# Stick-breaking attention in units of two neighbouring keys, in a two-layer hybrid trunk

**Profile.** One profiled execution on the slowest core, in us unless ns is written; L12 is line 12 of the kernel. 1 busy time (PEld: TensorE's weight loads), 2 busy tenths in 40 slices (PEclk: granted clock), 3 DMA queues, 4 the chain that ended last, 5 costly groups with the idle time before them and its releaser, 6 DMA issues.

```text
span 2376.8 us, 37695 instructions; the slowest of 8 cores (2356.4 to 2376.8 us)
## 1 busy us (share of the span) xinstructions
PE 2021.1 (85%) x9560; PEld 814.6 (34%) x9560; DVE 1573.8 (66%) x2422; ACT 1526.9 (64%) x2189; POOL 472.2 (20%) x497
## 2 busy tenths in 40 slices
PE   2769878988789988799888988899778998889898
PEld 1325332443224422234433533334222342223343
DVE  1757776588644878555886677758875487754583
ACT  1454775557776688894445467665768659889351
POOL 0010341012310023300241022211231101221032
PEclk9769998999899988899999999999998999889899
DMA  8628987744456434366676533344222351112443
GB/s 199 153 54 181 222 170 165 211 124 125 99 138 177 146 98 116 84 165 190 158 168 164 182 107 98 101 139 170 89 68 86 102 195 65 59 37 68 142 142 116
DMA packets 107052, 313.24 MB, mean 132 GB/s; under 512 B 12320, under 2 KB 13344, under 8 KB 106272
## 3 DMA queue, kind: packets, MB, share of 16 engines
q1 hardware_dynamic: 95904, 261.54, 34.2%
q0 software_dynamic: 10944, 49.29, 13.8%
HBM read 318.64 MB, written 66.06 MB: 162 GB/s over the span
## 4 chain that ended last, share of the span: by engine, by line
PE 50%; ACT 20%; DVE 13%; issue 13%; DMA 2%; POOL 1%; ACTq 1%; DVEq 0%; SPq 0%; POOLq 0%
PE ps L870 13%; PE ps L883 8%; PE ps L741 5%; PE ps L851 5%; ACT e L1001 4%; ACT sp L1016 4%; PE ps L730 4%; ACT L900 3%; PE ps L799 3%; ACT f L1007 3%; DVE acc L1234 3%; PE ps L790 2%; DVE e L1202 2%; PE ps L778 2%; DVE f L1211 2%
## 5 line engine op out<-in xcount | busy, mean ns | idle before, releaser
L870 PE MATMUL ps<-hT,W 128*128 128x512 bf16 x2816 | 680.1, 396 | 99.7 <-DVE G L1279 70.6
L870 PEld LDWEIGHTS ps<-hT,W 128*128 128x128 bf16 x2816 | 270.4, 101 | 467.1 <-issue 200.1
L1001 ACT ACTIVATE e<-ps 128x1024 bf16<-128x1024 f32 (+2 forms) x320 | 285.4, 892 | 160.6 <-PE ps L783 83.1
L1016 ACT ACTIVATE sp<-e 128x1024 f16<-128x1024 bf16 (+2 forms) x320 | 297.2, 929 | 141.8 <-DVE e L1202 132.2
L1202 DVE TENSOR_SCALAR e<-e 128x1024 bf16<-128x1024 bf16 (+2 forms) x320 | 171.4, 536 | 297.3 <-ACT e L1001 296.9
L1234 DVE SCALAR_TENSOR_TENSOR acc<-hc,pv,acc 128x512 f32<-128x512 f32 x480 | 365.2, 800 | 0.1
L883 PE MATMUL ps<-actb,W 128*128 128x512 bf16 x1408 | 354.7, 395 | 0.9 <-POOL actb L646 0.9
L1007 ACT ACTIVATE f<-ps 128x1024 bf16<-128x1024 f32 (+2 forms) x320 | 286.1, 894 | 30.6 <-PE ps L799 28.7
L1211 DVE TENSOR_TENSOR f<-e,f 128x1024 bf16<-128x1024 bf16 (+2 forms) x320 | 216.2, 676 | 107.7 <-ACT f L1007 105.1
L646 POOL TENSOR_TENSOR actb<-G,V 128x1024 bf16<-128x1024 f32 x88 | 208.0, 2381 | 328.2 <-ACT G L1102 325.9
L799 PE MATMUL ps<-sp,chs 128*128 128x512 f16 (+3 forms) x640 | 183.3, 370 | 86.6 <-ACT sp L1016 85.4
(11 more groups left out here) (108 smaller groups left out, 2082.1 us busy)
## 6 DMA issues: line engine op xcount, KB each, us to landing
W<-wb SPq DMA_DIRECT2D x252, 512.0 KB, 3.7
W<-wb SPq DMA_DIRECT2D x112, 352.0 KB, 3.1
xr<-xs SPq DMA_DIRECT2D x96, 256.0 KB, 3.6
W<-w POOLq DMA_DIRECT2D x36, 512.0 KB, 10.0
xr<-x SPq DMA_DIRECT2D x72, 256.0 KB, 4.5
wb<-W SPq DMA_DIRECT2D x36, 512.0 KB, 9.8
wb<-w POOLq DMA_DIRECT2D x36, 512.0 KB, 7.2
xs<-X SPq DMA_DIRECT2D x32, 256.0 KB, 5.0
```

Of the source, the lines that this page charges most:

```text
L870: ins = e.matmul(ps[:, b, :], lhsT=wt[:, 256 * kk + c:256 * kk + c + 128], rhs=hT2[:, kk, :], start=kk == 0, stop=kk == 7)
L1001: e.activation(out=ee[g % 3][:, :, c0:512], in_=ps[:, 0:2, c0:512], func=AF.Exp).then_inc(sm["e1"], 1)
L1016: e.activation(out=sp[g % 2][:, :, c0:512], in_=ee[g % 3][:, :, c0:512], func=AF.Ln, bias=1.0).then_inc(sm["ln"], 1)
```

**Starting point.**

- Median of 3 runs: 2377.56 us
- The profiled execution: 2378.37 us; span 2376.8 us (slowest core), cores 2356.4 to 2376.8 us
- Mean granted TensorE clock, die 0 / die 1: 0.931 / 0.931
- Busy, share of the span: TensorE 85%, VectorE 66%, ScalarE 64%, GpSimd 20%
- Chain that ended last, by engine: TensorE 50%, ScalarE 20%, VectorE 13%, issue 13%
- Busy in 1029 to 1108 us (down steps, then projections): TensorE 77.85, VectorE 38.49, ScalarE 58.08, GpSimd 5.03 us
- Busy in 871 to 950 us (up steps with 36 slots in 44): TensorE 63.55, VectorE 62.18, ScalarE 64.58, GpSimd 26.84 us

**Task.**

```python
# x: (8, 2048, 1024), 2 layers; per layer
p = rmsnorm(x) @ w_in                        # conv 256+256, sgu 256+256, q k v 512 each
y_a = silu(layernorm(causal_dwconv(a_val * sigmoid(a_gate), width 31)))
y_b = chunked_sgu(b_u, b_v)
# y_c: 8 heads of 64, stick breaking, strictly causal
z = q @ k.T * 64 ** -0.5
log_1m_beta = where(mask, -softplus(z), 0)
log_a = -softplus(-z) + cumsum(log_1m_beta, reverse=True) - log_1m_beta
y_c = where(mask, exp(log_a), 0) @ v
x = x + (concat(_rms(y_a), _rms(y_b), _rms(y_c)) * g_out) @ w_out
up = causal_dwconv(rmsnorm(x) @ w_up, width 3); gate, val = split(up)
x = x + (silu(gate) * val) @ w_down          # d_ff 2816
```

**Modification.** Two neighbouring keys (2m, 2m+1) are one pair, and a unit is 128 pairs: the keys of a 256-key block are stored even ones first, then odd ones, for k and v alike. With e0 and e1 the clamped exponentials of the pair, (1+e0)(1+e1) = 1 + mm with u1 = (e0+1)*e1, mm = e0 + u1. One ln(1+mm) per pair goes into the running sum, f = exp(-sum), and the pair's weights are e0*f and u1*f. The order in a window: `sa` 2u has z and exp of the even keys, A*V of unit u-2 and the logarithm of unit u-1; `sa` 2u+1 has the running sum and its exponential of unit u-1 ahead of z and exp of the odd keys. The step `sb` is gone; the logarithm is in `sa`. The diagonal's steps are 256 wide in place of 128. Twelve blocks of tile 1's projection are moved among the slots of tile 0, and TensorE no longer waits for all constants at the start.

```diff
-CLAMP = 2.35e17
+CLAMP = 3.58e9
     def slot_steps(i, n, fill=()):
         add("sa", i, n)
+        if n % 2:
+            add("mu", i, n)
+            add("cl", i, n)
         for f in fill:
             add(*f)
-        add("mu", i, n)
...
-                add("sb", a, done_s)
...
+        elif 6 <= n < 18:
+            add("inb", 1, n - 2)
+            add("ev", 1, n - 2)
...
-    ee = [alloc("e%d" % k, [128, 2, 512], BF16) for k in range(3)]
+    ee = [alloc("e%d" % k, [128, 2, 2, 512], BF16) for k in range(2)]
...
 # GpSimd
+                elif k == "cl" and s[2] < NSLOT[i]:
+                    g = UBASE[i] + s[2] // 2
...
+                    e.wait_ge(sm["uu"], g + 1)
+                    e.wait_ge(sm["su"], max(g - 1, 0))
+                    e.wait_ge(sm["sr"], rests(g - 1))
+                    e.tensor_tensor(out=mm[g % 2][:, :, c0:512], in0=ee[g % 2][:, 0, :, c0:512],
+                                    in1=ee[g % 2][:, 1, :, c0:512], op=ALU.add).then_inc(sm["mp"], 1)
 # TensorE
+                    if par == 1 and u >= 1:
...
+                        e.wait_ge(sm["ln"], g)
+                        for h in range(2):
+                            ins = e.matmul(ps[:, 2 + h, c0:512], lhsT=tri, rhs=sp[(g - 1) % 2][:, h, c0:512],
+                                           start=first, stop=last, skip_group_check=True)
+                        ins.then_inc(sm["su"], 1)
...
+                        for t in range(2):
+                            for h in range(2):
+                                hd = 2 * p + h
+                                ins = e.matmul(ps[64 * h:64 * h + 64, 4, c0:512],
+                                               lhsT=v[:, 2 * kb + t, 64 * hd:64 * hd + 64],
+                                               rhs=ee[(g - 2) % 2][:, t, h, c0:512], start=first and t == 0,
+                                               stop=last and t == 1, skip_group_check=True)
 # ScalarE
+                    if par == 1 and u >= 1:
...
+                        e.wait_ge(sm["su"], g)
+                        e.wait_ge(sm["mu"], g - 1)
+                        e.activation(out=ff[:, :, c0:512], in_=ps[:, 2:4, c0:512], func=AF.Exp,
+                                     scale=-1.0).then_inc(sm["e2"], 1)
                     if n < NSLOT[i]:
...
+                        e.activation(out=ee[g % 2][:, par, :, c0:512], in_=ps[:, 0:2, c0:512],
+                                     func=AF.Exp).then_inc(sm["e1"], 1)
+                    if par == 0 and 1 <= u <= NSLOT[i] // 2:
...
+                        e.wait_ge(sm["mp"], g)
+                        e.activation(out=sp[(g - 1) % 2][:, :, c0:512], in_=mm[(g - 1) % 2][:, :, c0:512], func=AF.Ln,
+                                     bias=1.0).then_inc(sm["ln"], 1)
 # VectorE
+                elif k == "cl":
...
+                        e.wait_ge(sm["e1"], SBASE[i] + n + 1)
+                        e.tensor_scalar_min(out=ee[g % 2][:, :, :, c0:512], in0=ee[g % 2][:, :, :, c0:512],
                                             scalar1=CLAMP).then_inc(sm["cp"], 1)
+                        e.wait_ge(sm["cp"], g + 1)
+                        e.scalar_tensor_tensor(out=od, in0=ev, scalar=1.0, in1=od, op0=ALU.add,
+                                               op1=ALU.mult).then_inc(sm["uu"], 1)
                 elif k == "mu":
...
+                        e.tensor_tensor(out=ee[g % 2][:, :, :, c0:512], in0=ee[g % 2][:, :, :, c0:512],
+                                        in1=ff[:, None, :, c0:512].broadcast_to([128, 2, 2, 512 - c0]),
                                         op=ALU.mult).then_inc(sm["mu"], 1)
```

More of the change, by code:

```diff
@@ L46, with unit @@
 SBASE = [sum(NSLOT[:i]) for i in range(9)]
-def slot(i, n):
+UBASE = [n // 2 for n in SBASE]
+def unit(i, u):
     J = i % 4
-    p, r = divmod(n, 4 * (J + 1))
-    kt = 4 * J + 3 - r
-    return p, kt, max(kt - 4 * J, 0) * 128, r == 0, kt == 0
+    p, r = divmod(u, 2 * (J + 1))
+    kb = 2 * J + 1 - r
+    return p, kb, max(kb - 2 * J, 0) * 256, r == 0, kb == 0
 DN_ORDER = [(0, 0), (0, 1), (1, 0), (1, 1), (0, 2), (0, 3), (1, 2), (1, 3)] + [(m, p) for m in range(2, 8) for p in range(4)]
 DN_POS = {mp: n + 1 for n, mp in enumerate(DN_ORDER)}
+INB_ORDER = [list(range(16)) for i in range(8)]
+INB_ORDER[1] = list(range(4, 16)) + list(range(4))
+INB_POS = [{g: n + 1 for n, g in enumerate(o)} for o in INB_ORDER]
 def rests(g):
-    i = max(j for j in range(8) if SBASE[j] <= max(g, 0))
-    return g - 4 * i - (g - SBASE[i]) // (4 * (i % 4 + 1))
+    if g <= 0:
+        return 0
+    i = max(j for j in range(8) if UBASE[j] <= g)
+    return g - 4 * i - (g - UBASE[i]) // (2 * (i % 4 + 1))
 def make_steps():
@@ L75, in slot_steps @@
         add("sa", i, n)
+        if n % 2:
+            add("mu", i, n)
+            add("cl", i, n)
         for f in fill:
             add(*f)
-        add("mu", i, n)
-        if n >= 2 and slot(i, n - 2)[4]:
-            add("ao", i, slot(i, n - 2)[0])
+        if n % 2 == 0 and n >= 4 and unit(i, n // 2 - 2)[4]:
+            add("ao", i, unit(i, n // 2 - 2)[0])
     def inout(a, o, f):
@@ L145, in inout @@
             add("inb", a, 1)
+            ks = INB_ORDER[a][2:] if a != 1 else [2, 3]
         if o is not None:
@@ L155, in inout @@
             add("sgq", a, 1)
-            for k in range(2, 16):
+            for k in ks:
                 add("inb", a, k)
@@ L169, in inout @@
                     add("cv", a, k - 2)
+            if a == 1:
+                for t in range(6, 12):
+                    add("cv", a, t)
     def chain(i):
@@ L236, in window @@
                 todo = todo[1:]
-                add("sb", a, done_s)
                 done_s += 1
-            if a is not None and n in (28, 29):
+            if a is not None and n in (28, 29, 30):
                 slot_steps(a, ns + n - 28)
@@ L263, in make_steps @@
     k = 17
-    for n in range(18):
+    for n in range(19):
         slot_steps(0, n)
         if n < 16:
-            add("sb", 0, n)
             while k < 17 + n + 1 and k < 31:
@@ L270, in make_steps @@
                 k += 1
-        if n < 8:
-            add("n1q", 1, n)
-        elif n == 8:
+        if n < 4:
+            add("n1q", 1, 2 * n)
+            add("n1q", 1, 2 * n + 1)
+        elif n == 4:
             add("n1m", 1)
             add("n1r", 1)
-        elif n < 17:
-            add("n1s", 1, n - 9)
+            for m in range(8):
+                add("n1s", 1, m)
+        elif 6 <= n < 18:
+            add("inb", 1, n - 2)
+            add("ev", 1, n - 2)
     for s in chain(0):
@@ L370, in bank_free @@
     if k == "inb":
-        return "ev", 16 * i + s[2] + 1
+        return "ev", 16 * i + INB_POS[i][s[2]]
     if k == "out":
@@ L394 @@
 _last = [None] * 8
+_open = False
 _free_run = {"ina", "inb", "out", "mx", "sgm", "n2m", "setup"}
@@ L398 @@
         _i, _k = _s[1], _s[2]
+        _u = _k // 2
+        _open = _k < NSLOT[_i] + 2
         if _k < NSLOT[_i]:
@@ L402 @@
             _age[0] = _age[1] = _n
[L403 to L406, removed]
+        if _k % 2 and _u >= 1:
+            if unit(_i, _u - 1)[3]:
+                BANK_WAIT["su", _i, _u - 1] = [_last[2], _last[3]]
+            _last[2] = _last[3] = ("e2", UBASE[_i] + _u)
             _age[2] = _age[3] = _n
-        if _k >= 2 and slot(_i, _k - 2)[3]:
-            BANK_WAIT["av", _i, _k - 2] = [_last[4]]
-            _last[4] = ("ao", 4 * _i + slot(_i, _k - 2)[0] + 1)
+        if _k % 2 == 0 and _u >= 2 and unit(_i, _u - 2)[3]:
+            BANK_WAIT["av", _i, _u - 2] = [_last[4]]
+            _last[4] = ("ao", 4 * _i + unit(_i, _u - 2)[0] + 1)
             _age[4] = _n
     elif _s[0] in _free_run or _s[0] in ("n1m", "cm", "cvm", "crm", "am", "fm", "up") or (_s[0] == "dn" and _s[3] == 0):
-        _c = min(range(8) if _s[0] in _free_run else (5, 6, 7), key=lambda b: (_age[b], b))
+        _c = min(range(8) if _s[0] in _free_run and not _open else (5, 6, 7), key=lambda b: (_age[b], b))
         _key = _s[:3] if _s[0] in ("ina", "inb", "out", "up", "dn", "mx") else _s[:2]
@@ L468, in build @@
     W = [alloc("W%d" % k, [128, 2048], BF16) for k in range(NRING)]
-    ee = [alloc("e%d" % k, [128, 2, 512], BF16) for k in range(3)]
-    sp = [alloc("sp%d" % k, [128, 2, 512], F16) for k in range(2)]
-    ff = [alloc("f%d" % k, [128, 2, 512], BF16) for k in range(2)]
+    ee = [alloc("e%d" % k, [128, 2, 2, 512], BF16) for k in range(2)]
+    sp_at = off[0]
+    mm = [alloc("mm%d" % k, [128, 2, 512], BF16) for k in range(2)]
+    sp = [alloc("sp%d" % k, [128, 2, 512], F16, at=sp_at + 2048 * k) for k in range(2)]
+    ff = alloc("f", [128, 2, 512], BF16)
     hc = alloc("hc", [128, 2, 542], F32)
@@ L506, in build @@
     ident = cb[:, 0:128]
[L507 to L510, removed]
+    maskk = [cb[:, 128:384], cb[:, 384:640]]
+    on1024 = cb[:, 640:768]
+    on512 = cb[:, 768:896]
+    on256 = cb[:, 896:1024]
     tri = ch[:, 0:128]
@@ L529, in _ @@
```

(95 more changed lines are left out.)

52 lines of the change are left out of this document (15 added, 37 removed).

**After the run.** Run time went up by 12.1%.

| | before | after |
|---|---|---|
| Median | 2378.93 us (4 runs) | 2666.38 us (4 runs, 2664.26 to 2667.9) |
| Ratio | | 1.1212, 95% interval 1.119 to 1.1234 |
| Span of the profiled execution | 2376.8 us | 2665.3 us (cores 2657.1 to 2665.3) |
| Mean granted TensorE clock of that core | 0.926 | 0.894 |

A forecast was written before the change was run, and what follows sets the result against it. ScalarE was taken to bound the down steps before, and a serial loop of 9.3 to 9.4 us a unit after. Terms +190, +25, +5, +40 and -30 gave +230 us: 2600 us, range 2490 to 2700.

The forecast's parts named there:

- ScalarE bounds the down steps of the kernel before: Down steps, before: ScalarE's three passes of a 128-key slot fill 2.83 us; a pair of slots costs about 5.9 us.
- The loop and its order: Down steps, after: logarithm, running sum, exponentials, VectorE's products and clamp, GpSimd's sum in one loop, 9.3 to 9.4 us a unit.
- 56 x 3.4, about +190: Down steps of the four windows ahead of the long tiles: 14 units each, 3.4 us more a unit, about +190 us.
- The shorter tiles' windows add about 25: Down steps in the windows of the shorter tiles: about 25 us more.
- TensorE's saved matmuls give back about 30 in the lighter up steps: Lighter up steps: half of the running-sum matmuls fall away on TensorE, about 30 us less.
- The dense up steps: Dense up steps: about 40 us more, since VectorE is also busy with the taps there.
- the first tile: First tile: about 5 us more, net of the projections moved into it.
- The strongest way to the other side: Loop hides behind up and down matmuls, GpSimd's sum far under 2.3 us: about 2300 us; chance of faster 0.07.

**Why the prediction was right in its time and wrong in some of its steps.**

The forecast was 2600 us (2490 to 2700), 0.85 for slower. The main cause of the measured 2666.38 us is the one that it named: the pair's form puts one serial loop through VectorE, GpSimd, ScalarE and TensorE around each unit of 256 keys, and no two units overlap in it. In the down steps a unit takes 8.8 to 9.05 us, where two slots of 128 keys took 5.7 to 6.0 us (medians; the means are 8.7 and 6.7 us). With GpSimd's sum (2.12 us) left out, the kernel took 2437.73 us with 6.50 us a unit; with the sum on VectorE (0.69 us) it took 2564.12 us with 7.33 us a unit, although VectorE's busy time rose by 78 us. So the length of the loop decides in the down steps, and not the load.

Point by point:

- That ScalarE bounds the down steps of the kernel before, as its three passes of a 128-key slot fill the 2.83 us from one exponential of z to the next: this step failed. In one long down stretch of 101 us TensorE was busy 94.08 us and ScalarE 87.79 us, and around the slot from which this was read (1040 to 1060 us) the chain of waits lies on TensorE for all but 5%. The three passes add up to 3.09 us, and not to 2.83, as their recorded times overlap. The forecast went on with a time per pair of slots, so this did not spoil the sum; but TensorE's own time stood as a floor of about the same height beside ScalarE's, which the prediction did not name.
- The loop and its order: right, station by station. The chain of waits of the kernel after shows 2.12 (sum), 1.06 (logarithm), 0.60 (running sum), 1.03 (exponential), 0.80 of the weight product's time to the clamp, 0.70, 1.24, and hand-overs: 8.77 us. The forecast of 9.3 to 9.4 us was 0.3 to 0.6 us long, mostly by the stations of VectorE and GpSimd: 1.22 us for the weight product in place of 1.3, 0.69 for the clamp in place of 0.8, 2.12 for the sum in place of 2.3.
- "56 x 3.4, about +190" in the four long down stretches: the term was mis-sized, it was +143.8 us. The loop was shorter than forecast, and the 5.9 us for two slots before was too low for a mean: 6.7 us before and 8.7 us after make 2.0 us a unit, 114.5 us in 56 units. The other 29 us lie at the ends of the stretches, most of them ahead of a stretch's first exponential of the sum (12 to 13 us after, 4 to 5 us before), which the prediction did not count.
- "The shorter tiles' windows add about 25": this step failed, it was +68.9 us. The prediction shows no working for it; 25 us over the 26 units there is 1 us a unit, as if the matmuls and other work between the units hid most of the loop. Units take 10.2 to 11.05 us in these stretches, against 7.5 to 8.4 us for two slots before, so the loop was not hidden. With the sum left out these stretches took 274.8 us (before 261.8, changed kernel 330.7), so 56 of the 69 us go with GpSimd's sum. That a unit is longer here than in the long stretches may come from the taps and the other work of VectorE between the loop's stations, which is an argument from the order of the steps and wasn't isolated.
- "TensorE's saved matmuls give back about 30 in the lighter up steps": this failed outright, those steps took 18.0 us more: 21.4 us more ahead of the two 48-slot tiles, 3.4 us less in the others. It is not the sum that ate the gain, since without it these steps took 737.9 us, with it 735.7 (before 717.7); what did was not isolated. Over the whole kernel TensorE's busy time fell by 32 us only: the same 1,408 down matmuls took 400.8 us of it in place of 354.7, with the mean clock of the core at 0.894 in place of 0.926; without the sum they took 357.1 us at 0.928.
- The dense up steps, forecast +40, measured +45.0, of which 39.6 us go when the sum is left out; the first tile, forecast +5, measured +10.0.
- The strongest way to the other side, a GpSimd sum far shorter than 2.3 us: it took 2.12 us for 128x1024 bf16. Even with no sum at all the kernel stays 2.2% (1.7 to 2.7) slower than before.

The total came out 66 us low: a term 46 us too large stood beside two that were 44 and 48 us too small, 10 us are missing in the dense up steps and the first tile, and 2378 + 230 was rounded down to 2600. That the large errors have opposite signs is luck: with one sign throughout they would have made some 155 us, and the time would have lain outside the range. The loop was found; its cost in the lighter stretches, and what bounded the kernel before, were not.

After the result the same reasoning failed once more. I expected 2430 to 2520 us of another order that cuts the loop (odd exponential and clamp ahead of the exponential of the sum and the weight product), and it took 2625.13 us, with 7.3 to 7.6 us a unit. I had listed two loops. Of one of them, sum, logarithm, odd exponential, clamp, pair's product, I had the sum too short: it took 2.85 us and not 2.12, since the new order lays it beside VectorE's weight product, and the loop 7.31 us and not 6.8. And I had missed a third, through TensorE's own order: weight product, A*V, down matmuls, odd z, odd exponential, clamp, pair's product, and the next weight product. With that order and the sum also on VectorE, and so inside that third loop, the kernel took 2743.59 us, with 9.2 to 9.4 us a unit.

What stays open: how the +63 us of the up steps divide. Without the sum they took 1092.4 us, with it on GpSimd 1129.8, with it on VectorE 1151.9, before 1066.8; latency, VectorE's load and the blocking of VectorE by GpSimd may all act there and were not taken apart. Nor was what the lower granted clock costs by itself, or what the diagonal's wider steps cost, or the projections moved into the first tile.

**What to carry to other kernels.**

Before work is moved to an idle engine, write down the order of each engine's instructions and follow every closed loop through them, the engine's own order included; where the longest loop is longer than the busiest engine's work for a unit, it sets the unit's time, however empty the engines are. Here ScalarE was relieved of 228 us and the kernel lost 287 us, because the relief came with a loop of 8.8 us around each unit, with two new stations in it. And when a loop is cut, look for the next one before a time is forecast: here it ran through the in-order TensorE, with unrelated matmuls between two of its stations. Look too at what the new order lays side by side: GpSimd's sum grew by 0.73 us beside a VectorE product.

**What the runs showed of the hardware.**

A sum of 128x1024 in bf16 takes 2.12 us on GpSimd and 0.69 us on VectorE (medians), 3.1 times. The Trainium skill, "GPSIMD Engine Reference", section "3.1 Elementwise — side-by-side cycle accounting", has 1.96 times for a float32 sum of 2048 elements; for bf16 the measurement here is the one to use.

VectorE's operations with both inputs in SBUF can be held up by GpSimd, and the other way round. All taps of the convolution in the kernel after, and then the evictions of the up projections with PSUM as one input (min/median/max ns):

```profile
L1277 DVE SCALAR_TENSOR_TENSOR acc<-hc,pv,acc x480: 734/746/3074, 60.2 to 2326.2; 128x512 f32<-128x512 f32 x160
```

```profile
L1319 DVE SCALAR_TENSOR_TENSOR G<-ps,pv,G x176: 735/744/752, 239.0 to 2614.2; 128x511 f32<-128x511 f32 x176
```

The tap's median is 746 ns and its longest 3074 ns; the 311 of 480 that touch no GpSimd tensor operation took at most 750 ns, and the 42 that lie wholly under such operations took 1433 ns in the mean. Of the 352 evictions of this line (G and V) 96 lay wholly under GpSimd's tensor operations, and none of them took over 752 ns. The taps' mean rose from 800 to 930 ns, 62 us over 480 of them; about half of that is the new sum, as it is 865 ns without it. In the other direction the sum took 2.85 us where it started 0.35 us into a VectorE product of 1.22 us. The Trainium skill, "SBUF — State Buffer", section "Who interferes with whom", states it as an exclusive lock on a shared pair of ports: a VectorE instruction with two SBUF inputs contends with a GpSimd instruction that reads SBUF, and one with at most one SBUF input, outside the 2-port modes, does not. The trace agrees on both kinds.

The cost of an idle TensorE can go on behind the idle time. With the other order and the sum on VectorE, five matmuls that began 1.0 us after the end of an idle time of 3.38 us took 2.24 us, where five take 1.24 us; the granted clock in these 2.2 us was 0.52, so nearly all of them ran at 1.2 GHz. Where those matmuls lay inside the loop, that 1.0 us was paid in the unit. It does not follow every such idle time: in the changed kernel six matmuls that began 0.85 us after the end of an idle time of 3.42 us took 1.47 us, at a granted clock of 1.00.
